# A decoder layer with expert retrieval: the first stage in another order, with tiles 0 and 1 by turns and the last key tiles behind the match

## The edit

The steps of the prologue stand in another order. Tiles 0 and 1 are projected by turns, as their weights come; their products sit in four PSUM places. The tokens of tile 1 are loaded right after the first piece of weights, the rows of tiles 0 and 1 after the convolution's first weights, and those of tiles 2 and 3 after its last. A third place takes convolution weights, so that the load of pair j waits for the projection of pair j-3 instead of j-2. The 31 taps are issued in four parts with other steps between them. Two splits of later token tiles move into the output projection; mixed_a moves to another place in memory, and the last split no longer waits for the output projection. The keys of tiles 6 and 7 stand behind the match and its copy in the list, with their norms within and behind the choice. The scaling of h2 moves from VectorE to ScalarE, ahead of the choice; the first dot product waits for it.

```diff
 CHOOSE = 7
+TAP_STEPS = 4
+CONV_PLACE = [0, 1, 2, 0, 1]
 DIAGS = 4
...
 def query_steps(s, p):
-    steps = [("query", s, p, b) for b in range(QUERY_STEPS)] + [("copy_query", s, p)] + [("spread", s)] * (p == 0)
-    steps += [("turn_query", s, p), ("copy_turned", s, p), ("match", s, p), ("copy_match", s, p)]
-    chosen = [("choose", s, p, i) for i in range(CHOOSE)]
-    return steps + chosen[:4] + [("norm2", s)] * (p == 0) + chosen[4:]
+    first = p == 0
+    steps = [("query", s, p, b) for b in range(QUERY_STEPS)] + [("copy_query", s, p)] + [("spread", s), ("norm2", s)] * first
+    steps += [("turn_query", s, p), ("copy_turned", s, p), ("match", s, p), ("copy_match", s, p)] + [("h2", s)] * first
+    return steps + [("choose", s, p, i) for i in range(CHOOSE)]
 def keys_of(n):
...
         steps += [("outputs", s, h), ("scale", s, h)]
-    steps += [("combine", s), ("combine_squares", s), ("combine_sums", s)] + [("w_out", s, i) for i in range(4)]
-    steps += [("combine_norm", s), ("turn_a", s), ("copy_a", s)] + [("w_out", s, i) for i in range(4, KT)]
+    steps += [("combine", s), ("combine_squares", s), ("combine_sums", s)] + [("split_x", AHEAD[2])] * (s == 0) + [("w_out", s, i) for i in range(4)]
+    steps += [("combine_norm", s), ("turn_a", s), ("copy_a", s)] + [("split_x", AHEAD[3])] * (s == 0) + [("w_out", s, i) for i in range(4, KT)]
     return steps + [("add_x", s), ("turn_h2", s), ("copy_h2", s)]
-ROOM = {"scores": 2, "turn_probs": 1, "combine": 3, "add_x": 3, "turn_h2": 3, "copy_query": 1, "turn_query": 2, "match": 99}
+ROOM = {"scores": 2, "turn_probs": 1, "combine": 3, "turn_a": 1, "add_x": 2, "turn_h2": 1}
 def prologue():
-    def tile(n, *between):
-        steps = kv_steps(n)
-        return steps[:KT] + [("turn_k", n - 1)] * (n in (1, 3)) + steps[KT:KT + 2] + list(between) + steps[KT + 2:]
-    first = kv_steps(0)
-    steps = [("split_x", 0)] + [("split_w", 0, k) for k in range(KT)] + [("token_rms", 0)]
-    steps += first[:KT] + [("split_w", 1, k) for k in range(4)] + [("key_sums", 0)] + [("split_w", 1, k) for k in range(4, KT)]
-    steps += [("key_norm", 0), ("split_x", 1)] + first[KT + 2:]
-    steps += kv_steps(1)[:KT // 2] + [("own",), ("constants",)] + tile(1, ("token_rms", 1))[KT // 2:]
-    steps += [("conv_in", 0), ("split_x", 2), ("conv_in", 1), ("glu",), ("conv_in", 2), ("turn_k", 1), ("conv_in", 3), ("conv_in", 4),
-              ("split_x", 3), ("q",)]
-    steps += kv_steps(2)[:KT] + [("turn_q",), ("short",)] + kv_steps(2)[KT:] + [("ln_mean",), ("token_rms", 2), ("split_x", 4)]
-    steps += tile(3, ("ln_var",), ("token_rms", 3))
-    ahead = [x for n in AHEAD for x in (keys_of(n) + [("key_sums", n), ("key_norm", n)] + (values_of(n) + [("value_out", n)] if n not in LATE else []))]
-    turn_at = {}
-    def turn_keys(n=None):
-        for m in sorted(turn_at):
-            if m == n or len(steps) >= turn_at[m]:
-                steps.append(("turn_k", m))
-                del turn_at[m]
+    def together(steps, other, behind):
+        mixed = steps[:behind]
+        for x, y in zip(steps[behind:], other):
+            mixed += [x, y]
+        return mixed + other[len(steps) - behind:]
+    splits = [("split_w", c, k) for c in range(2) for k in range(KT)]
+    steps = [("split_x", 0)] + splits[:2] + [("split_x", 1)] + splits[2:]
+    steps += together(keys_of(0), keys_of(1), 2)
+    values = together(values_of(0), values_of(1), 1)
+    steps += values[:10] + [("own",)] + values[10:]
+    steps += [("token_rms", 0), ("value_out", 0), ("value_out", 1), ("key_sums", 0), ("conv_in", 0), ("key_norm", 0), ("key_sums", 1), ("constants",)]
+    steps += [("conv_in", 1), ("turn_k", 0), ("key_norm", 1), ("glu",), ("taps", 0), ("conv_in", 2), ("turn_k", 1), ("taps", 1)]
+    steps += [("q",), ("split_x", 2), ("taps", 2), ("q_norm",), ("conv_in", 3), ("taps", 3), ("split_x", 3), ("conv_in", 4)]
+    steps += keys_of(2) + [("turn_q",), ("short",), ("ln_mean",), ("token_rms", 1), ("split_x", 4), ("key_sums", 2), ("key_norm", 2)]
+    steps += values_of(2) + [("value_out", 2), ("turn_k", 2), ("ln_var",)]
+    steps += keys_of(3) + [("token_rms", 2), ("split_x", 5), ("key_sums", 3), ("key_norm", 3)]
+    steps += values_of(3) + [("value_out", 3), ("token_rms", 3)]
+    ahead = keys_of(AHEAD[0]) + values_of(AHEAD[0]) + keys_of(AHEAD[1])
+    later = []
+    def put(step):
+        steps.append(step)
+        while later and later[0][0] <= len(steps):
+            steps.append(later.pop(0)[1])
     def fill(room):
         while room and ahead:
-            step = ahead[0]
-            if step[0] == "key" and step[2] == 0 and step[1] > AHEAD[0]:
-                turn_keys(step[1] - 1)
-            ahead.pop(0)
-            steps.append(step)
+            step = ahead.pop(0)
+            put(step)
             room -= 1
-            while ahead and ahead[0][0] not in ("key", "value"):
-                step = ahead.pop(0)
-                steps.append(step)
-                if step[0] == "key_norm":
-                    turn_at[step[1]] = len(steps) + 10
-                if step == ("value_out", AHEAD[0]):
-                    steps.append(("split_x", AHEAD[2]))
-    fill(4)
-    steps += [("turn_k", 3)]
-    fill(4)
-    steps += [("split_x", 5)]
+            if step[-1] == KT - 1:
+                n, at = step[1], len(steps)
+                if step[0] == "value":
+                    put(("value_out", n))
+                else:
+                    later.extend([(at + 2, ("key_sums", n)), (at + 6, ("key_norm", n)), (at + 10, ("turn_k", n))])
+    fill(3)
+    put(("turn_k", 3))
+    fill(2)
+    last = keys_of(AHEAD[2]) + keys_of(AHEAD[3])
     for step in attention_steps(0) + query_steps(0, 0):
-        steps.append(step)
-        if step == ("w_out", 0, KT - 1):
-            steps.append(("split_x", TT - 1))
+        if step == ("choose", 0, 0, 0):
+            steps += [x[1] for x in later]
+            steps += last
+            later.clear()
+        put(step)
         fill(ROOM.get(step[0], 0))
-        turn_keys()
-    turn_keys(TT - 1)
-    return steps
+        if step == ("choose", 0, 0, 3):
+            put(("key_sums", AHEAD[2]))
+        if step == ("choose", 0, 0, 4):
+            put(("key_norm", AHEAD[2]))
+    assert not ahead and not later
+    return steps + [("key_sums", AHEAD[3]), ("turn_k", AHEAD[2]), ("key_norm", AHEAD[3])]
 PROLOGUE = prologue()
...
     spread([x for n in LATE for x in values_of(n) + [("value_out", n)]], 0, 7)
+    at[1].insert(0, ("turn_k", TT - 1))
     spread(query_steps(0, 1), 7, 12)
...
     places = {"W": 2, "T": 2, "K": 1, "V": 1}
+    special = {("key", 1): "V", ("value", 0): "W", ("value", 1): "W", ("key", TT - 1): "W"}
     kind = {"own": "T", "conv_in": "T", "q": "W", "turn_q": "T", "key": "K", "value": "V", "turn_k": "T", "ln_mean": "T",
             "ln_var": "T", "scores": "W", "turn_probs": "W", "outputs": "T", "combine": "T", "turn_a": "T",
-            "w_out": "W", "spread": "W", "turn_h2": "T", "query": "T", "turn_query": "T", "match": "T", "rms_sum": "W"}
-    until = {"key": "key_norm", "value": "value_out", "scores": "exp", "turn_probs": "copy_probs", "outputs": "scale", "combine": "combine_norm",
-             "turn_a": "copy_a", "w_out": "add_x", "spread": "norm2", "rms_sum": "norm2", "turn_h2": "copy_h2", "query": "copy_query",
+            "w_out": "W", "spread": "W", "turn_h2": "T", "query": "T", "turn_query": "T", "match": "T", "rms_sum": "T"}
+    until = {"key": "key_norm", "value": "value_out", "scores": "exp", "turn_probs": "copy_probs", "outputs": "scale", "combine": "combine_norm", "q": "q_norm",
+             "turn_a": "copy_a", "w_out": "add_x", "spread": "h2", "rms_sum": "norm2", "turn_h2": "copy_h2", "query": "copy_query",
              "turn_query": "copy_turned", "match": "copy_match"}
     jobs, turns = {}, {}
     free_from = {(w, i): -1 for w in places for i in range(places[w])}
     def add(at, job):
-        w = kind[job[0]]
+        w = special.get(job, kind[job[0]])
         i = min(range(places[w]), key=lambda i: free_from[w, i])
...
     values = mem.sb("values", [P, TT, DA])
+    w_conv.append(Memory(nc, mem.at - 8192, mem.at).sb("w_conv2", [P, KT, 2 * P]))
     over = Memory(nc, at, mem.at)
...
     own = over.sb("own", [P, KT, COLS])
+    mixed_a = over.sb("mixed_a", [P, HEADS, T])
     mem.at = over.end
...
     x_hi[0] = mem.sb("x_hi0", [P, KT, P], F32R)
-    mixed_a = Memory(nc, at, mem.at).sb("mixed_a", [P, HEADS, T])
     conv_out = mem.sb("conv_out", [P, 2 * CT, PIECES, T])
...
                 sp.dma_start(wq_places[i][:], a["wq"][p]).then_inc(wq_loaded[i], 16)
+            def weights(c, i):
+                ks = slice(2 * i, 2 * i + 2)
+                sp.dma_start(w_kv[:, c, ks], a["w_kv"][:, ks, c * DA:(c + 1) * DA]).then_inc(w_kv_loaded[c * KT // 2 + i], 16)
+            def conv_weights(j):
+                sp.dma_start(w_conv[CONV_PLACE[j]][:], a["w_conv"][j]).then_inc(w_conv_loaded[j], 16)
```

(138 more changed lines are left out.)

## What the kernel has to compute

```python
def reference(x, ...):
  for l in range(DEPTH):            # DEPTH 1, SEQ 1024, D_MODEL 1024
    x = x + hybrid_mixer(rmsnorm(x, norm1_g[l]), w_in[l], ...)
    x = x + peer(rmsnorm(x, norm2_g[l]), peer_wq[l], peer_keys[l], peer_u[l], peer_v[l])

def hybrid_mixer(h, w_in, ...):
  q, k, v, cf_a, cf_gate, sc_b, sc_c, sc_x = jnp.split(h @ w_in, ...)
  q, k = rmsnorm(q, q_norm_g), rmsnorm(k, k_norm_g)      # in groups of 64 channels
  a = rmsnorm(diff_attention(q, k, v, lam), subln_g) * (1.0 - lam_init)
  u = causal_depthwise_conv(cf_a * jax.nn.sigmoid(cf_gate), cf_dw) + cf_dw_b   # 31 taps
  u = jax.nn.silu(group_layernorm(u, cf_ln_g, cf_ln_b, CF_GROUPS))
  c = sc_b * causal_depthwise_conv(sc_c * sc_x, sc_w)                          # 3 taps
  return jnp.concatenate([a, u, c], axis=-1) @ w_out

def peer(h, wq, keys, u_tab, v_tab):                     # by chunks of 128 tokens
  q = (xc @ wq).reshape(128, 8, 2, 128)
  sub = jnp.einsum("thcd,hcnd->thcn", q, keys)
  ...                                                    # 16 best of each half, 16 best of their 256 sums
  act = gelu(jnp.einsum("thkd,td->thk", u_tab[eid], xc))
  return jnp.einsum("thk,thkd->td", softmax(sel_s) * act, v_tab[eid])
```

## The kernel as it stood

| What | Value |
|---|---|
| median of three runs | 649.98 us |
| time of the profiled execution | 649.45 us |
| its span, core 5, the slowest | 647.3 us |
| spans of the eight cores | 639.8 to 647.3 us |
| busy share: PE, VectorE, ScalarE, GpSimd | 67%, 51%, 33%, 25% |
| moved by the gathers | 134.23 MB of 172.75 MB, 61.0% of the span of 16 DMA engines |
| chain that ended last: DMA, PE, DVE | 40%, 27%, 14% |
| keys of tile 0 start on PE | 10.72 us |
| last value matmul of tile 1 starts | 42.46 us |
| convolution projections and q on PE | 44.01 to 82.03 us |
| keys of tile 3 start on PE | 94.03 us |
| first scores of piece 0 start | 111.83 us |
| first match ends on PE (177.39 and 0.66) | 178.05 us |
| its copy starts on ScalarE | 188.67 us |
| first step of the choice starts on VectorE | 192.41 us |
| first and second half of the experts chosen | 199.12 and 210.81 us |
| first dot product starts | 211.82 us |

### Its profile

One profiled execution on the slowest core, in us unless ns is written; L12 is line 12 of the kernel. 1 busy time (PEld: TensorE's weight loads), 2 busy tenths in 40 slices (PEclk: granted clock), 3 DMA queues, 4 the chain that ended last, 5 costly groups with the idle time before them and its releaser, 6 DMA issues.

```text
span 647.3 us, 5563 instructions; the slowest of 8 cores (639.8 to 647.3 us)
## 1 busy us (share of the span) xinstructions
PE 434.5 (67%) x1726; PEld 204.7 (32%) x1726; DVE 327.6 (51%) x793; ACT 216.0 (33%) x554; POOL 164.6 (25%) x168
## 2 busy tenths in 40 slices
PE   3788899695952793776684865475655565666665
PEld 2578678461641451342331221021021121010000
DVE  4776655322025503669336736745735835734333
ACT  4622124321100423267632523342423432332222
POOL 3110021101023112043132333252343343242210
PEclk9998899988877798779797887587596687555556
DMA  7885651610004959899999999999999999999994
GB/s 230 274 301 171 252 194 34 276 50 0 1 0 155 353 176 321 309 293 344 336 350 337 340 320 343 329 347 341 314 343 346 341 348 324 318 346 345 344 342 188
DMA packets 27181, 172.75 MB, mean 267 GB/s; under 512 B 3984, under 2 KB 4112, under 8 KB 9104
## 3 DMA queue, kind: packets, MB, share of 16 engines
q0 software_dynamic: 18432, 134.23, 61.0%
q1 hardware_dynamic: 8720, 38.17, 16.7%
HBM read 171.86 MB, written 0.52 MB: 266 GB/s over the span
## 4 chain that ended last, share of the span: by engine, by line
DMA 40%; PE 27%; DVE 14%; issue 8%; ACT 7%; POOL 2%; SPq 2%; DVEq 0%; POOLq 0%; ACTq 0%
DMA rows<-in_table,expert 34%; PE out_ps L732 10%; PE out_ps L853 6%; DVE rows L1307 5%; PE turn_ps L703 4%; DMA wq_pair<-in_wq 3%; DMA own<-in_own_t 2%; PE turn_ps L820 2%; PE turn_ps L767 1%; POOL rows L649 1%; ACT act_out L1023 1%; PE wide_ps L790 1%; SPq L520 1%; PE wide_ps L711 1%; POOL group_r L654 1%
## 5 line engine op out<-in xcount | busy, mean ns | idle before, releaser
L853 PE MATMUL out_ps<-rows,diag 128*64 128x512 f32 x512 | 193.5, 850 | 146.7 <-ACT diag L1026 146.3
L1307 DVE CUSTOM_DVE_ANT_0 rows<-rows,h 128x1024 f32<-128x1024 f32 x128 | 156.2, 1224 | 163.7 <-DMA rows<-in_table,expert 162.3
L649 POOL DMA_INDIRECT rows<-in_table,expert x128 | 136.5, 1066 | 291.3 <-PE out_ps L853 230.5
L853 PEld LDWEIGHTS out_ps<-rows,diag 128*64 128x64 f32 x512 | 33.2, 172 | 275.4 <-ACT diag L1026 263.9
L1021 ACT ACTIVATE act_out<-act_in 128x1 f32<-128x1 f32 x128 | 25.9, 202 | 238.7 <-DVE act_in L1307 238.4
L654 POOL TENSOR_TENSOR group_r<-group_r,minus_half 128x8 f32<-128x8 f32 x11 | 18.5, 1677 | 138.0 <-DVE group_r L1152 138.0
L1026 ACT ACTIVATE diag<-ident_dup,act_out 128x64 f32<-128x64 f32 x128 | 44.6, 348 | 4.2
L732 PE MATMUL out_ps<-w_hi,x_hi 128*128 128x512 f32 x80 | 34.8, 436 | 15.6 <-DVE w_kv_lo L1215 13.5
L1023 ACT ACTIVATE act_out<-act_out,gate 128x1 f32<-128x1 f32 x128 | 37.7, 295 | 4.4
L732 PE MATMUL out_ps<-w_kv_lo,x_hi 128*128 128x512 f32 x80 | 32.6, 408 | 0.0
L732 PE MATMUL out_ps<-w_hi,x_t_lo 128*128 128x512 f32 x80 | 32.5, 407 | 0.0
(11 more groups left out here) (172 smaller groups left out, 525.7 us busy)
## 6 DMA issues: line engine op xcount, KB each, us to landing
wq_pair<-in_wq SPq DMA_DIRECT2D x3, 2048.0 KB, 9.5
w_conv<-in_w_conv SPq DMA_DIRECT2D x5, 1024.0 KB, 7.4
w_kv<-in_w_kv SPq DMA_DIRECT2D x8, 512.0 KB, 11.9
x_tok<-in_x_tok SPq DMA_DIRECT2D x8, 512.0 KB, 11.0
w_out<-in_w_out SPq DMA_DIRECT2D x1, 4096.0 KB, 13.4
wq_late<-in_wq SPq DMA_DIRECT2D x2, 2048.0 KB, 14.3
x_t<-in_x_t SPq DMA_DIRECT2D x5, 512.0 KB, 11.4
w_q<-in_w_q SPq DMA_DIRECT2D x1, 2048.0 KB, 22.2
```

What stands on the lines that cost most here:

```text
L649: pool.indirect_dma_start(rows[b][:], None, table, bass.IndirectOffsetOnAxis(ap=expert[:, g:g + 1], axis=0)).then_inc(gathered[b], 16)
L853: last = pe.matmul(sum_place(g // SLOTS, half), diag[g % DIAGS][:], rows[ROW_PLACE[g]][:, D + half * HALF:D + (half + 1) * HALF], start=Fa ...
L1307: dve.tensor_tensor_reduce(out=row[:, 0:D], in0=row[:, 0:D], in1=h2[g // SLOTS][:], scale=1.0, scalar=0.0, op0=ALU.mult, op1=ALU.add, accu ...
```

## Expected

The slots were taken as bound by DMA, the end following the first gather one for one. Tail 24 + attention 6 - first stage 2 = 28 us, with some slack lost to a colder PE clock: 622 us, range 606 to 636.

## On the chip

Run time went down by 1.5%.

The changed kernel takes 640.4 us (median of four executions, 638.56 to 641.06) against 649.59 us before (648.37 to 650.03): a ratio of 0.9853, with a 95% interval of 0.9823 to 0.9883. It is 9.2 us less, clear of the noise, but under the 2% from which a kernel is counted as faster here. The forecast was 622 us, 606 to 636. One thing has to be known to read the number: in each of these four executions between four and six of the eight cores had a lower mean TensorE clock than the others, and the same kernel, run again later, took 626.8 us.

What follows compares the result with a forecast made beforehand.

Steps and rivals of the forecast that it cites:

- attention and tail: The stretches from first scores to first gather: 24 us gained in the tail and 6 us in the attention.
- the first stage: Prologue up to attention start: gains some 10 us up to tile 3's keys, pays them back; attention starts 2 to 5 us later.
- the tail: From piece 0's output projection to the gathers: first gather 18 to 20 us behind it instead of 46, giving 24 us.
- the attention: Inside the attention: the load of tile 6 and the slow PE after it leave the path, giving 6 us.
- two waits leave the path: Before the first gather: 7.20 us of PE behind tile 7's split and tile 5's norm, and tile 6's 3.33 us load.
- The wait in the first stage: Near 85 to 99 us: tile 4 queues behind late row loads, its split precedes tile 2's norm; PE idles some 12 us.
- The end should follow the start of the gathers one for one: In the DMA-bound slots: the change moves the start of the gathers, and the end moves by the same amount.
- some slack lost to a colder PE clock: On PE, set beside the net gain of 28 us: a colder clock loses some slack; no size given.

## Looking back

### Why the prediction was wrong

The main cause of the measured 640.4 us: the changed order of attention and tail gives 33 us, and most of that is taken back, about 14 us by a lower TensorE clock on four to six cores in the executions that were measured, and about 10 us by a wait that the new first stage brings. In numbers, by medians: 649.6 us before; 616.7 us with the new attention and tail behind the old first stage; 626.8 us with the new first stage as well, in a second run of the changed kernel where five of six executions kept the clock; 640.4 us for the same kernel in the run that gave the result. The kernel before took 649.6 us beside the first, second and last of these and 652.2 beside the third, so these parts are good to some 3 us (by the ratios to the kernel before they are 34, 17 and 8 us). The forecast was 30 us for attention and tail, 2 us for the first stage and nothing for the clock, which gave 622 us; it missed by 18 us, 14 of them in the clock and 8 in the first stage, less 3 that the tail gave more.

**The tail and the attention: right, and a little more.** The forecast was 24 us for the tail and 6 for the attention, because the copy of the match and the choice no longer wait for the keys and the norm of tile 6, and two waits leave the path. With this part alone the kernel took 616.72 us, 33 us less. The steps held in detail where the clock was at 1.00: in the second run of the change the attention took 34.5 us on every core against 41.1 to 43.4 before, the first gather came 18.5 us after the output projection (18 to 20 forecast, 46 before), the third 22.4 us (22 to 24 forecast). On the cores at 0.81 in the first run these were 39.4, 20.0 and 25.6 us.

**The wait in the first stage: right in its mechanism, too small in its net.** The forecast named the wait: the loads of the last two tiles' rows stand behind the norm of tiles 2 and 3, the tokens of tile 4 stand behind those rows, and the norm of tile 2 stands behind the split of tile 4, so that PE idles 12 us near 85 to 99. Measured were 16.99 us, from 81.5 to 98.5 us on the slowest core; it ended where it was forecast and began earlier, since PE came sooner to it: the keys of tile 2 start at 69.70 us where they started at 82.03, a gain of 12 us (10 forecast). With the two row loads put behind tile 4 alone, the idle time fell to 5.41 us and the kernel took 614.55 us, where the unaltered change took 626.79 us on the same chip. The forecast let attention start 2 to 5 us later than on the last core before, which started it at 111.83 us, and took the lower end, 2, into its sum. The last core of the change started it at 117.47 us in the second run, 5.6 us later, and the mean of the eight cores 8.3 us later (115.5 against 107.2), since the other cores had started from 102.82 us on. The new first stage costs 10 us against the old one with the same tail (626.8 against 616.7), not 2; on one chip alone it is 8 us (624.65 against 616.72), though the kernel of 624.65 us also had the norm of tile 7 behind the first dot product. Without most of the wait the new first stage is level with the old one within what two chips can tell (614.55 against 616.72).

**"The end should follow the start of the gathers one for one": too good by 4 us.** In the mean over the eight cores, second run of the change against the kernel before, the first gather came 27.4 us earlier, the first dot product 23.7 us and the end of the span 23.1 us. So 3.7 us go before the first dot product, which waits for the norm of tile 7, which waits on GpSimd behind gathers that wait for the keys of tile 7. From the first dot product on the end does follow one for one. (On the slowest cores alone the steps are 29.0, 25.1 and 22.2 us; the stretch from the first dot product to the end differs by 5 us from core to core in either kernel, 432.7 to 437.6 and 432.8 to 438.4 us.) Moving that norm behind the dot product brought the dot product 4 us closer to the gathers, but gave no end that differs measurably (ratio 0.9632 against 0.9597).

**The clock: the step that failed.** The forecast gave "some slack lost to a colder PE clock" and no number, so its sum held nothing for it. In the profiled execution four cores show a granted clock of 1.00 from 120 to 160 us, the 2.4 GHz level, and four show 0.81, although PE is busy nearly all the time on either. On these the 24 matmuls of a key tile take 6.32 us instead of 5.45. From the first scores to the first dot product the four at 1.00 take 69.1 to 69.3 us and the four at 0.81 take 77.2 to 77.3 us, in one execution of one program: 8 us each. From there to the end the two groups overlap, 433.3 to 438.5 us and 435.3 to 442.1 us. The cores at 1.00 end at 617.0 to 624.1 us, 23 us under the slowest of before at the latest, which is what the forecast's sum describes; the others end at 627.5 to 636.4 us. The metric takes the last core. The value 0.81 is neither the 1.2 GHz nor the 2.4 GHz level. The Trainium skill, on the page "TensorE: Matmul & The Clock Gate", in "Part 1: The HAM clock gate", tells of a peak-current limiter that takes the whole die to 13/16 of the clock, 1.95 GHz, under dense matmuls on its cores. The trace agrees with the level: 13/16 is 0.81. It disagrees with the grouping: here the cores 0 and 1 are lowered while 2 and 3 keep 1.00, and 6 and 7 while 4 and 5 keep it.

What is not settled is when that happens. It was there in all four executions of the result, and in all four of the kernel with the row loads moved on one chip, but in one of six executions of each of them on a second chip; in none of four with the old first stage; in one of four with the norm of tile 7 moved, whose work is the same up to 180 us. The kernel before has it too: of its 30 executions beside these runs seven had two to four cores at a mean of 0.735 to 0.755, and they took 656.9 to 664.0 us where the others took 647.4 to 653.6. So it is no fixed property of the change. The result set four executions with lowered cores against four of the kernel before that took 648.4 to 650.0 us, as that kernel does without them; like with like, by medians, the change is worth some 19 us with them (640.4 against 659.3) and some 24 without (626.4 against 650.3). Whether the denser first stage makes lowered cores more frequent was argued and not shown. The one try at that, taking tiles 0 and 1 in sequence, left PE as busy as it was and could not tell.

The range of 606 to 636 was therefore too narrow on its upper side by the price of the clock alone: the kernel in the condition that the sum assumed took 626.8 us.

### What to carry to other kernels

When every engine and the load queue walk fixed lists, moving a computation later moves every load that waits for its result, and all loads behind those in the queue: two row loads with a new place in time held PE for 17 us, and putting them behind the tokens that PE needs next gave 12 us back. Weigh a change of such an early stage against all cores, not against the one core that the profile shows: here the last core started its attention 5.6 us later than before, the mean core 8.3 us later, and the end came 8 to 10 us later. Split a change like this into its halves before judging it: this one gains 33 us in one half and loses 10 in the other. And read the clock of every core before comparing medians: four executions of one kernel took 640.4 us and six took 626.8.

### What the runs showed of the hardware

- Cores of one execution can differ in the granted clock for over 80 us: 0.81 on cores 0, 1, 6 and 7 and 1.00 on cores 2 to 5 from 120 to 160 us, with matmuls of 512 columns recorded at 0.43 us instead of 0.39 us. The former ended at 627.5 to 636.4 us, the latter at 617.0 to 624.1 us. In the profiled executions they came in pairs (0 and 1, 2 and 3, 4 and 5, 6 and 7).
- The same program took 640.4 us (four executions) and 626.8 us (six) in two runs, while the program before took 649.6 and 652.2 us beside it. Of 30 executions of the program before seven had two to four cores at a mean clock of 0.735 to 0.755 and took 656.9 to 664.0 us, the others 647.4 to 653.6 us.
- After the wait of 17 us, in which PE did nothing, the granted clock was 0.62 from 80 to 100 us, and a transpose group of four that takes 0.60 us at 75.0 us took 1.09 us at 98.5 us.
